# The order of high and low products of a chunk when the weights are stationary

## What was changed

In a turned chunk the order was: per bank, for each of the two row tiles, the high product and then the low one (in the last row tile of a block the low one first). Now all high products of a chunk stand together and all low ones stand together, the banks inside; even chunks take the high ones first, odd chunks the low ones. The first and the last chunk of a block do this for banks 0 and 1 and then for banks 2 and 3. The products, their operands and the signals stay what they were.

```diff
@@ -668,20 +668,25 @@
             def turned_chunk(blk, k, t):
 
                 pe.wait_ge(s_lo, blk * BLK + (k + 1))
-                for f in range(4):
-                    if k == 0 and f % 2 == 0 and (not isinstance(t, int) or t > 0):
-                        pe.wait_ge(s_turned, t * 2 + (f // 2 - 1))
-                    for i in range(CK):
-                        rows, cols = CK * k + i, slice(f * P, f * P + P)
-                        first, last = k == 0 and i == 0, k == BLK - 1 and i == CK - 1
-                        both = xT[:, rows].rearrange("p h s -> p (h s)")
-                        if not last:
-                            nc.tensor.matmul(ps[:, f], w_hi[:, k % NSPL, i, cols], both, start=first, stop=False)
-                        ins = nc.tensor.matmul(ps[:, f, S:2 * S], w_lo[:, k % NSPL, i, cols], xT[:, rows, 0],
-                                               start=False, stop=False)
-                        if last:
-                            ins = nc.tensor.matmul(ps[:, f], w_hi[:, k % NSPL, i, cols], both, start=False, stop=True)
-                    if k == BLK - 1 and f == 1:
+
+                def high(f, i):
+                    both = xT[:, CK * k + i].rearrange("p h s -> p (h s)")
+                    return nc.tensor.matmul(ps[:, f], w_hi[:, k % NSPL, i, f * P:f * P + P], both,
+                                            start=k == 0 and i == 0, stop=k == BLK - 1 and i == CK - 1)
+
+                def low(f, i):
+                    return nc.tensor.matmul(ps[:, f, S:2 * S], w_lo[:, k % NSPL, i, f * P:f * P + P],
+                                            xT[:, CK * k + i, 0], start=False, stop=False)
+
+                products = (high, low) if k % 2 == 0 else (low, high)
+                for banks in ((0, 1), (2, 3)) if k in (0, BLK - 1) else ((0, 1, 2, 3),):
+                    if k == 0 and (not isinstance(t, int) or t > 0):
+                        pe.wait_ge(s_turned, t * 2 + (banks[0] // 2 - 1))
+                    for product in products:
+                        for i in range(CK):
+                            for f in banks:
+                                ins = product(f, i)
+                    if k == BLK - 1 and banks[0] == 0:
                         ins.then_inc(s_half, 1)
                 ins.then_inc(s_used, 1)
 
```

## What the kernel has to compute

```python
# x is (1, 256, 2048)
proj = x @ w_in                       # even layer: 2048 x 5120, odd layer: 2048 x 6144
mix  = mixer(proj) @ w_out            # 2048 x 2048
x    = layer_norm(ALPHA * x + mix)
h    = relu(x @ w1)                   # 2048 x 8192
x    = layer_norm(ALPHA * x + (h * h) @ w2)   # 8192 x 2048
```

## Where the time went without the edit

| what | value |
|---|---|
| median of three runs (lowest to highest) | 2187.76 us (2187.63 to 2188.05) |
| profiled execution, its own time | 2188.2 us |
| its span | 2186.4 us |
| PE / PEld busy | 2159.7 us (99%) / 1836.9 us (84%) |
| DVE / ACT / POOL busy | 66% / 47% / 1% |
| chain of waits, by engine | PE 96%, DVE 1%, DMA 1% |
| chain of waits, by line | L679 30%, L680 16%, L695, L696 and L697 15% each, L683 2% |
| granted TensorE clock, mean | 0.998 |
| DMA | 409.05 MB, mean 187 GB/s |

### Profiler output for the unedited kernel

The page is one execution under the profiler, slowest core; times in us unless marked ns, Lnnn a source line. Parts: engine busy times, 40 slices in busy tenths (PEclk is TensorE's granted clock), DMA queues, the critical chain, the costliest instruction groups (busy, mean ns, idle before and its releaser), DMA issues.

```text
span 2186.4 us, 29150 instructions
## 1 busy us (share of the span) xinstructions
PE 2159.7 (99%) x11058; PEld 1836.9 (84%) x11058; DVE 1432.2 (66%) x1480; ACT 1021.9 (47%) x1224; POOL 28.5 (1%) x38
## 2 busy tenths in 40 slices
PE   8999999999999999999999999999999999999997
PEld 7888888888888888888888888888888888888886
DVE  5766666756665666566787666567656665666557
ACT  4445656444444444444645545554444444444443
POOL 2000000000000000000000000000000000000002
PEclk9999999999999999999999999999999999999999
DMA  8554564655555555555564555555655555555552
GB/s 278 174 173 165 177 236 155 231 192 184 188 195 186 186 192 192 192 173 196 169 218 158 187 168 173 176 171 187 225 187 186 195 190 192 174 194 190 192 192 96
DMA packets 203809, 409.05 MB, mean 187 GB/s; under 512 B 6800, under 2 KB 9088, under 8 KB 202736
## 3 DMA queue, kind: packets, MB, share of 16 engines
q1 hardware_dynamic: 201920, 398.94, 54.7%
q0 software_dynamic: 1840, 9.44, 1.3%
HBM read 406.26 MB, written 2.10 MB: 187 GB/s over the span
## 4 chain that ended last, share of the span: by engine, by line
PE 96%; DVE 1%; SPq 1%; DMA 1%; ACT 0%; issue 0%
PE ps L679 30%; PE ps L680 16%; PE ps L695 15%; PE ps L697 15%; PE ps L696 15%; PE ps L683 2%; DMA raw<-in_ev_w_in 1%; PE ps L767 0%; SPq L273 0%; PE ps L735 0%; PE ps L808 0%; SPq L275 0%; PE ps L715 0%; PE ps L713 0%; PE ps L714 0%; PE ps L766 0%
## 5 line engine op out<-in xcount | busy, mean ns | idle before, releaser
L364 ACT ACTIVATE w_hi<-raw 128x1024 fp32r<-128x1024 f32 x752 | 790.3, 1059 | 832.1 <-PE ps L697 479.1
L981 DVE TENSOR_TENSOR w_lo<-raw,w_hi 128x1024 fp32r<-128x1024 f32 x752 | 902.7, 1220 | 358.3 <-ACT w_hi L364 358.0
L679 PE MATMUL ps<-xT,w_hi 128*128 128x512 f32 x2880 | 1034.1, 401 | 4.4 <-DVE xT L1011 3.7
L680 PE MATMUL ps<-xT,w_lo 128*128 128x256 f32 x3072 | 830.5, 281 | 0.0
L679 PEld LDWEIGHTS ps<-xT,w_hi 128*128 128x128 f32 x2880 | 542.1, 188 | 130.4 <-DVE xT L1011 4.7
L680 PEld LDWEIGHTS ps<-xT,w_lo 128*128 128x128 f32 x3072 | 580.7, 189 | 17.1
L695 PE MATMUL ps<-w_hi,yT 128*128 128x512 f32 x1240 | 484.1, 390 | 0.0
L697 PE MATMUL ps<-w_hi,yT 128*128 128x512 f32 x1240 | 482.7, 389 | 0.0
L696 PE MATMUL ps<-w_lo,yT 128*128 128x512 f32 x1240 | 482.4, 389 | 0.0
L1053 DVE TENSOR_TENSOR res<-ps,res 128x1024 f32<-128x1024 f32 x131 | 160.4, 1224 | 187.6 <-PE ps L697 187.6
L697 PEld LDWEIGHTS ps<-w_hi,yT 128*128 128x128 f32 x1240 | 232.8, 188 | 48.8
(11 more groups left out here) (182 smaller groups left out, 897.6 us busy)
## 6 DMA issues: line engine op xcount, KB each, us to landing
raw<-in_mlp_w SPq DMA_DIRECT2D x256, 1024.0 KB, 5.0
raw<-in_od_w_in SPq DMA_DIRECT2D x48, 1024.0 KB, 5.2
raw<-in_ev_w_in SPq DMA_DIRECT2D x36, 1024.0 KB, 5.0
raw<-in_ev_w_out SPq DMA_DIRECT2D x16, 1024.0 KB, 5.0
raw<-in_od_w_out SPq DMA_DIRECT2D x16, 1024.0 KB, 5.0
raw<-in_ev_w_in SPq DMA_DIRECT2D x8, 512.0 KB, 12.9
res<-in_x SPq DMA_DIRECT2D x8, 256.0 KB, 10.5
rg<-in_ln_mix_g POOLq DMA_DIRECT2D x2, 1024.0 KB, 5.2
```

What stands on the lines that cost most here:

```text
L364: nc.scalar.activation(flat(w_hi[:, k % NSPL]), flat(raw[:, k % NRAW]), ACT.Copy).then_inc(s_hi, 1)
L679: nc.tensor.matmul(ps[:, f], w_hi[:, k % NSPL, i, cols], both, start=first, stop=False)
L680: ins = nc.tensor.matmul(ps[:, f, S:2 * S], w_lo[:, k % NSPL, i, cols], xT[:, rows, 0], start=False, stop=False)
L981: nc.vector.tensor_tensor(flat(w_lo[:, k % NSPL]), flat(raw[:, k % NRAW]), flat(w_hi[:, k % NSPL]).bitcast(F32), ALU.subtract).then_inc(s_ ...
```

## Measured

New time over old: 0.9952, so close to no change.

The changed kernel takes 2176.80 us (median of five runs, 2176.28 to 2177.71); the kernel before took 2187.76 us beside it. That is 10.96 us less, a ratio of 0.9952 with a 95% interval of 0.9942 to 0.9963. The time lies in the range of the prediction, but the gain is a little under half of the forecast 23 us.

What follows compares the result with a forecast made beforehand. TensorE, 99% busy, was taken to bound the kernel; 21.5 us from 2,688 pairs and some 1.5 us from the 384 pairs of last chunks summed to 23 us saved, giving 2165 us, range 2144 to 2184.

Steps and rivals of the forecast that it cites:

- That TensorE bounds the turned blocks, so that its order counts in full: TensorE, 99% busy with 96% of the chain of waits, passes what the order of its products saves straight to the end.
- That fewer changes of width help: In a block's last chunk, ordered high, low, low, high, a pair takes 0.345 to 0.35 us, against 0.353 in strict alternation.
- The price of a low product, 0.117 us, and with it 0.345 us a pair: In long runs a low takes 0.117 us and a high 0.228; 2,688 pairs outside last chunks save 0.008 each, 21.5 us.
- the case of 0.339 us a pair and 2147 us: On TensorE, lows run at exactly half of 0.226 us, giving 0.339 us a pair and a time near 2147 us.
- The case of a low at 0.12 and a high at 0.23 us, near 2178 us: On TensorE, lows stay at 0.12 us and highs at 0.23, giving a time near 2178 us.
- the forecast's prices: Savings on TensorE: 0.008 us for each of 2,688 pairs, 21.5 us, and some 1.5 us from 384 pairs of last chunks.
- That all 48 turned blocks gain alike: Unstated: the saving, 0.008 us a pair, was applied to all 2,688 pairs outside last chunks, without telling mixers from MLP loops.
- The way to the other side: Long runs of lows fall to load or issue pace, 0.132 us a low: 0.358 a pair, about 2203 us; slower, chance 0.10.

## Looking back

### Why the direction was right and the gain under half of the forecast

The main cause of the 11 us: in the MLP loops TensorE loses time while single 256-column products alternate with 512-column ones, and the change ends that. In the kernel before a turned block of 64 pairs took 22.58 us in the loops; with the products grouped it takes 22.28 us, 0.298 us less. When the order was left alternating and the narrow products were widened to 512 columns, each product took 0.2267 us, just what an unbroken run of 512-column products takes, so the loss needs the unequal widths. When the alternation was kept and only the banks were rotated, the kernel took 2187.18 us, no gain at all. Unequal widths are not enough for the loss, though: one strictly alternating block of the second layer's mixer ran at 0.3467 us a pair in the kernel before, without any loss, where those of the loops took 0.3533 us. The change made that block 0.09 us slower. What decides between the two paces stays open.

**That TensorE bounds the turned blocks, so that its order counts in full**, was right: the chain of waits lies on it for 97% of the span, and the saving at the last turned block (11.4 us) reaches the end.

**That fewer changes of width help**, read from the last chunk of a block, where two narrow products already stood together, was right in the loops. That clue carried further than the prediction took it. With runs of only two in every chunk the kernel took 2176.40 us, the same as with runs of up to 16.

**The price of a low product, 0.117 us, and with it 0.345 us a pair**, is the step that failed. I took the low as a little below the 0.12 us of two adjacent ones, because I thought long runs would go on getting cheaper. They do not: deep in a run lows come 0.1200 us apart, and with 320 columns 0.1467 us. With 0.2267 us for 512 columns, the slope is 0.42 ns a column (one column a cycle at 2.4 GHz, the level the granted clock of 0.998 stands for), plus 0.0133 us for every product of these three widths. The two paces add up to 0.1200 + 0.2267 = 0.3467 us a pair, and where the low products had 256 columns no stretch of 32 products, half of them low, went below that in any of the kernels, beyond the last digit. Before, a pair cost 22.58 / 64 = 0.3528 us on the average of a block. By this estimate at most 0.0061 us could be saved on each, 0.39 us a block or 19 us for all 3,072 pairs. The forecast of 23 us was above what was there, and the case of 0.339 us a pair and 2147 us, with a low at half the price of a high, was out of reach. The case of a low at 0.12 and a high at 0.23 us, near 2178 us, which the prediction named beside its sum, is about what came.

On the average of the changed loop blocks a low takes 0.1191 us and a high 0.2291 us, where the sum had 0.117 and 0.228. Over 3,072 pairs that is 6.5 us from the lows and 3.4 us from the highs, of the 12 us that are missing. Most of the rest is in the mixers, as told below.

**What is left of that bound after the change** is the step from lows to highs. 64 pairs at 0.3467 us are 22.19 us, and the changed block takes 22.28 us: its 6 steps cost 0.016 us each. With highs first in every chunk there were 9 steps, 22.35 us a block and 2179.59 us in all. In runs of two some 31 steps cost 0.10 us together, 0.003 us each. A step grows dearer with the run of lows behind it: taking each run of lows and the highs behind it against 0.1200 and 0.2267 us, it costs 0.004 us after two lows, 0.014 after four, 0.018 after eight and 0.020 after sixteen. So long runs win nothing over pairs.

**That all 48 turned blocks gain alike** was the second miss, and an unstated one. The 30 blocks of the MLP loops gave 8.7 of the 11.4 us; the forecast's prices (56 pairs at 0.008 and 8 at 0.004 us a block) would have given them 14.4. The other 18 were counted for 8.6 us and gave 2.7. Even of these, 1.2 us fell before the second block starts and are not shown to come from the order, as that block started at 37.15 us with the banks alone rotated, at 37.36 in the changed kernel and at 38.57 before. In a mixer block, 26.61 us became 26.59. In the mixers an alternating pair was already cheaper than in the loops: 0.350 us before and 0.349 us after (the mean start-to-start times of a high and a low, added), so that some 0.0015 us a pair was to be had there, and not the 0.005 of the loops. The mean hides several paces, of which the loops show only the dear one. What makes alternation cheaper there wasn't tried.

**The way to the other side, that a long run of narrow products falls to the pace of weight loads or of issue at 0.132 us**, did not come. A limit of this kind shows lower: with low products of 192 columns they came 0.112 us apart, where the line through the wider ones would make 0.093, and 256 columns stay above it at 0.1200. The Trainium skill, TensorE: Matmul & The Clock Gate, section LDWEIGHTS (loading the stationary operand), gives the time of a load as its columns / 1.2 ns, by which an estimate for 128 columns is 107 ns; the 0.112 us measured lies just above that, which fits a floor of weight loads, but no run here changed the load alone.

### What to carry to other kernels

When TensorE is the bound and products of two widths alternate, read the pace of the alternating pairs first. If it lies above the sum of the two single paces, put at least two of the narrow ones side by side; pairs gave all that long runs gave here (2176.40 against 2176.80 us). Before forecasting such a gain, bound it: find the pace of an unbroken run for each width, add them up, and compare with the block as it stands. And do so for each kind of block: those with other work around their chunks may have nothing to give.

### What the runs showed of the hardware that was not expected

- Alternation of one 512-column and one 256-column product costs 0.006 us a pair in the loops, in a cycle of three pairs (0.361, 0.349, 0.350 us), and nothing in one block of the same kernel (0.3467 us a pair over 54 pairs). Alternation of two 512-column products with the same tiles costs nothing (0.2267 us each). What in the engine loses this time stays open; the runs only tie it to the widths.
- Every product with its own weight load costs 0.0133 us above its columns (0.1200 us at 256, 0.1467 at 320, 0.2267 at 512, each deep in a run); at 192 columns it takes 0.112 us and not 0.093. The Trainium skill, TensorE: Matmul & The Clock Gate, section Back-to-back issue gap, gives N / 2.4 + 2.5 ns for the isolated gap, 216 ns at 512 columns, and about 131 ns for a sustained stream of loads and matmuls; here it is 226.7 ns, and the measurement decides.
- After a long run of narrow products some wide ones come slower: in the changed kernel the first five of a run of 16 come 0.231 to 0.236 us apart but for the third (0.228), by their means over all such runs, and the rest at 0.2267. The cause was not found.
